# Entering the second feed-forward in four parts of 256 columns instead of two of 512, with fewer idle products

## Chip, cores, metric

The kernel runs on all 8 cores of one Trainium2 chip. The metric is the device time of the slowest core, in microseconds. A profile is one execution; its page and timeline are those of core 7, the slowest.

## What is computed

One layer of a streaming encoder for a prompt of 512 frames and a sample stream of 64 frames, all in float32, with D = 1024 and a hidden width of 2816. The part around the change, cut from the reference:

```python
def rms_norm(x, g):
    y = x32 * lax.rsqrt(jnp.mean(x32 * x32, axis=-1, keepdims=True) + EPS)
    return (y * g)

def swiglu_half(x, pre_g, w_gate, w_up, w_down, post_g):
    h = rms_norm(x, pre_g)
    u = jax.nn.silu(h @ w_gate) * (h @ w_up)
    return x + 0.5 * rms_norm(u @ w_down, post_g)

def run_layer(x, pos, token_mix, ff1, mix, ff2):
    x = swiglu_half(x, *ff1)
    ...
    x = x + rms_norm(merged @ w_out, mix_post_g)
    x = swiglu_half(x, *ff2)
    return x, new_state
```

## The kernel before

**Work per core.** The first feed-forward and the mixer's inputs are computed for the tokens that a core's share needs. From the output projection on, a core works on its own 74 tokens (OWN) only: the products have 74 rows and 512 columns of weights. Float32 values are multiplied in three passes: a high part of both factors, high times low, and low times high (`passes`). Both parts of the weights are made on the core.

**Chunks of weights.** The tail streams the weights in chunks of 128 x 1024: 8 of `out` (w_out), 44 of `gu` (gate and up, 4 to a block of 256 hidden columns, 11 blocks) and 22 of `dn` (down). G0 is the first `gu` chunk. SyncE's queue (`stream_sp`) loads two chunks at a time into a ring of seven slots of two; a slot is loaded anew when DVE has made the low parts of both (`w_lo`). ACT copies a chunk to its high part W_HI (`split_hi`, line 1198), DVE subtracts for its low part W_LO (`split_lo`, 1203). There are five pairs of W_HI and W_LO; PE takes a chunk when W_LO is done (`chunk_ready`), six products for each chunk of `out` or `gu`.

**Order.** Each engine's order is written out by hand, and an engine runs its instructions in that order; semaphores tie the engines together. No scheduler stands between the code and the queues.

**The entrance of the second feed-forward.** After the last product of `out`, ACT takes the squares of the result in PSUM (lines 1882, 1885) and the root (1892); DVE scales the result by the norm weights into SCALED (2184), takes the reciprocal of the root (2186) and writes X2 = SCALED x reciprocal + X1 (2189), in two halves of 512 columns. PE transposes each half in four pieces of 74 x 128 (1665) into PSUM bank 4 or 5. DVE multiplies them by the pre-norm weights into H2, 128 x 296 each (2200); ACT copies H2 to H2_HI (1899); DVE subtracts for H2_LO (2203). The root-mean-square of X2 isn't needed for the products: it is applied behind them, as X2_INV. Ahead of the transposes PE makes six idle products into bank 0 (`keep_busy`, line 451, two records each) and behind them three.

Behind its part of the entrance ACT splits chunks G0+3 and G0+4, squares X2 (1905), splits G0+5, takes the second root, loads the table for Silu and splits G0+6 and G0+7; then comes Silu of block 0 (SG, 1927). DVE makes the low parts in the same order, the reciprocal X2_INV (2209), then U of block 0 (2229). PE runs the four chunks of block 0, three of block 1, the transposes of U (1676), and the fourth chunk of block 1; and so on for all blocks.

In the profile's names numbers are left out: X1 and X2 are X, H2 is H, H2_HI is H_HI, U2 is U, the reciprocals are COLS, and the identity of the transposes appears as FILL.

Of the kernel before, what the change touches and what calls it, by code (L numbers as in the profile page):

```python
# [14 lines left out]
P = 128  # L15
D = 1024
KD = D // P
# [144 lines left out]
def build(nc, a, outs):  # L162
    (o_y, o_kv, o_kr, o_C, o_m) = outs
    ctx = ExitStack()
    with ctx:
# [1492 lines left out]
                    last.then_inc(w_used, 1)  # L1658

        def ffn2_pe(pe):  # L1660
            keep_busy(0, 6)
            for b in range(2):
                pe.wait_ge(o["x2"], b + 1)
                for k in range(b * KD // 2, (b + 1) * KD // 2):
                    last = nc.tensor.transpose(PS[:, 4 + b, k % 4 * OWN:(k % 4 + 1) * OWN], X2[:, k * P:(k + 1) * P],
                                               IDENT[0:OWN, 0:OWN])
                last.then_inc(o["x2_T"], 1)
            keep_busy(0, 3)


            def hidden_turned(g):
                pe.wait_ge(o["ug"], g + 1)
                if g >= 2:
                    pe.wait_ge(o["u_lo"], g - 1)
                for j in range(2):
                    last = nc.tensor.transpose(PS[:, 2 + g % 2, j * OWN:(j + 1) * OWN], U2[:, g % 2, j * P:(j + 1) * P],
                                               IDENT[0:OWN, 0:OWN])
                last.then_inc(o["u_T"], 1)

            for g in range(NBLOCK):  # L1680
                if g >= 2:
                    pe.wait_ge(o["ug"], g - 1)
                for i in range(BLOCK_CHUNKS):
                    c = CHUNK["gu", BLOCK_CHUNKS * g + i]
                    chunk_ready(pe, c)
                    hi, lo = chunk_tiles(c, 2, 2 * GB)
                    for j in range(2):
                        k = 2 * i + j
                        if g == 0 and k % (KD // 2) == 0:
                            pe.wait_ge(o["h2_lo"], 1 + k // (KD // 2))  # L1690
                        for s, (w, x) in enumerate(passes(hi[:, j], lo[:, j], H2_HI[:, k], H2_LO[:, k])):
                            last = nc.tensor.matmul(PS[0:OWN, g % 2, :], x, w, start=k == 0 and s == 0, stop=k == KD - 1 and s == 2)  # L1692
                    last.then_inc(w_used, 1)
                    if i == 2 and g:
                        hidden_turned(g - 1)

            BANK_FIRST = JF - 4
            for k in range(BANK_FIRST):  # L1700
                if k == 2:
                    hidden_turned(NBLOCK - 1)
                if k % 2 == 0:
                    pe.wait_ge(o["u_lo"], k // 2 + 1)
                token_products(pe, CHUNK["dn", k], UT_HI, UT_LO, k, JF - 1)
            pe.wait_ge(o["u_lo"], NBLOCK)
            for b in range(2):
                for k in range(BANK_FIRST, JF):
                    token_products(pe, CHUNK["dn", k], UT_HI, UT_LO, k, JF - 1, (b,))
# [163 lines left out]
            return ap.rearrange("p (k n) -> p k n", n=OWN)  # L1873

        HALVES = (slice(0, 512), slice(512, D))
        TILE_HALVES = (slice(0, KD // 2), slice(KD // 2, KD))
        G0, D0 = CHUNK["gu", 0], CHUNK["dn", 0]

        def result_squares(act, n, last_chunk):
# [14 lines left out]
        def ffn2_act(act):  # L1894
            result_squares(act, 1, CHUNK["out", KD - 1])
            result_root(act, 0, 2, 1, 1.0 / D)
            for b, ks in enumerate(TILE_HALVES):
                act.wait_ge(o["h2"], b + 1)
                nc.scalar.activation(H2_HI[:, ks], H2[:, ks], ACT.Copy).then_inc(o["h2_hi"], 1)
            split_hi(act, G0 + 3)  # L1900
            split_hi(act, G0 + 4)
            for b, half in enumerate(HALVES):

                act.wait_ge(o["sq"], b + 2)
                nc.scalar.activation(YS[:, half], X2[:, half], ACT.Square, accum_out=NORMS[:, 1, b:b + 1]).then_inc(o["sq"], 1)
            split_hi(act, G0 + 5)
            result_root(act, 1, 4, 2, 1.0 / D)
            nc.scalar.activation(WARM[:], EPSC[:], ACT.Silu)

            def hidden_high(g):  # L1910
                act.wait_ge(o["u_T"], g + 1)
                nc.scalar.activation(UT_HI[:, 2 * g:2 * g + 2], by_tile(PS[:, 2 + g % 2, 0:2 * OWN]), ACT.Copy).then_inc(o["u_hi"], 1)

            for g in range(NBLOCK):
                first = G0 + BLOCK_CHUNKS * (g + 1)
                for c in range(first + (2 if g == 0 else 0), first + 2):
                    split_hi(act, c)
                if g:
                    hidden_high(g - 1)
                for c in range(first + 2, first + BLOCK_CHUNKS):  # L1920
                    split_hi(act, c)

                act.wait_ge(w_used, first)
                act.wait_ge(o["h2_lo"], 3)
                if g >= 2:
                    act.wait_ge(o["ug"], g - 1)
                nc.scalar.activation(SG[:, g % 2], PS[0:OWN, g % 2, 0:GB], ACT.Silu, scale=X2_INV).then_inc(o["silu"], 1)
            for c in range(D0 + BLOCK_CHUNKS, D0 + BLOCK_CHUNKS + 2):
                split_hi(act, c)
            hidden_high(NBLOCK - 1)  # L1930
            for c in range(D0 + BLOCK_CHUNKS + 2, D0 + JF):
                split_hi(act, c)
            nc.scalar.activation(WARM[:], EPSC[:], ACT.Sqrt)
            result_squares(act, 2, CHUNK["dn", JF - 1])

            result_root(act, 2, 6, 3, 4.0 / D)
# [236 lines left out]
            for c in range(3):  # L2173
                split_lo(dve, G0 + c)

        def result_dve(dve, i, n, gains, root, inv, added, out, done, scale, eps):

            V = nc.vector
            for b, half in enumerate(HALVES):

                dve.wait_ge(o["sq"], 2 * n + b + 1)
                if b == 0:
                    V.tensor_scalar(NORMS[:, i, 2:3], NORMS[:, i, 0:1], scale, eps, ALU.mult, ALU.add).then_inc(o["part"], 1)
                V.tensor_tensor(SCALED[:, half], PS[0:OWN, 6 + b, :], gains[:, half], ALU.mult).then_inc(o["scaled"], 1)
            dve.wait_ge(roots, root)
            settle(dve, "dve", dve_step, V.reciprocal(inv, NORMS[:, i, 3:4]))
            for b, half in enumerate(HALVES):
                dve.wait_ge(o["scaled"], n + b + 1)
                V.scalar_tensor_tensor(out=out[:, half], in0=SCALED[:, half], scalar=inv, in1=added[:, half], op0=ALU.mult,
                                       op1=ALU.add).then_inc(done, 1)  # L2190

        def ffn2_dve(dve):
            V = nc.vector
            dve.wait_ge(gains_in, 32)
            result_dve(dve, 0, 0, MIX_POST, OUT_ROOT, Y_INV, X1, X2, o["x2"], 1.0 / D, EPS)
            g = GROW["ff2_pre_g"]
            for b, ks in enumerate(TILE_HALVES):
                dve.wait_ge(o["x2_T"], b + 1)
                gain = over(GCOLS[:, g + ks.start:g + ks.stop].rearrange("p (k o) -> p k o", o=1), P, KD // 2, OWN)
                V.tensor_tensor(H2[:, ks], by_tile(PS[:, 4 + b, 0:KD // 2 * OWN]), gain, ALU.mult).then_inc(o["h2"], 1)  # L2200
            for b, ks in enumerate(TILE_HALVES):
                dve.wait_ge(o["h2_hi"], b + 1)
                V.tensor_tensor(H2_LO[:, ks], H2[:, ks], H2_HI[:, ks].bitcast(F32), ALU.subtract).then_inc(o["h2_lo"], 1)
            split_lo(dve, G0 + 3)
            dve.wait_ge(o["sq"], 3)
            V.tensor_scalar(NORMS[:, 1, 2:3], NORMS[:, 1, 0:1], 1.0 / D, EPS, ALU.mult, ALU.add).then_inc(o["part"], 1)
# [9 lines left out]
            for g in range(NBLOCK):  # L2216
                first = G0 + BLOCK_CHUNKS * (g + 1)
                for c in range(first + (g == 0), first + 2):
                    split_lo(dve, c)
                if g:  # L2220
                    hidden_low(g - 1)
                for c in range(first + 2, first + BLOCK_CHUNKS):
                    split_lo(dve, c)

                dve.wait_ge(o["h2_lo"], 3)
                dve.wait_ge(o["silu"], g + 1)
                if g >= 2:
                    dve.wait_ge(o["u_T"], g - 1)
                V.scalar_tensor_tensor(out=U2[:, g % 2], in0=PS[0:OWN, g % 2, GB:2 * GB], scalar=X2_INV, in1=SG[:, g % 2],
                                       op0=ALU.mult, op1=ALU.mult).then_inc(o["ug"], 1)  # L2230
# [2 lines left out]
            hidden_low(NBLOCK - 1)  # L2233
            for c in range(D0 + BLOCK_CHUNKS + 2, D0 + JF):
                split_lo(dve, c)
            result_dve(dve, 2, 2, FF2_POST, DOWN_ROOT, Z_INV, X2, SCALED, o["done"], 4.0 / D, 4 * EPS)


        def mix_pool(pool):
# [225 lines left out]
```

## Time and profile before

| what | value |
|---|---|
| time, median of 3 runs | 616.03 us (615.42 to 617.10) |
| profiled execution, its own time | 617.47 us |
| its span on core 7, from the first to the last instruction | 614.8 us |
| spans of the eight cores | 610.4 to 614.8 us |
| mean granted clock of PE on core 7 | 0.991 |
| busy on core 7: PE, DVE, ACT | 596.7, 518.2, 379.1 us |

The profiled execution lies 1.44 us above the median. The time is 2.7 us more than the longest span: what lies around the first and the last instruction. A share of busy time is an average over the whole run; what a place costs is read from the timeline and the chain of waits there. In the timeline a row gives start, duration, engine, line, instruction and tiles, count of merged instructions, and in square brackets the idle time ahead of it and what ended it. A row of several instructions gives the time from the first's start to the last's end. PEld is PE's weight load, which runs ahead of its matmul.

### The profile page before, as it was taken

The numbers are of one execution on the slowest core, as the hardware profiler recorded it, in microseconds if no ns is written. First come the engines' busy times: TensorE is split into PE (matmuls) and PEld (weight loads), VectorE is DVE, ScalarE is ACT, GpSimd is POOL, SyncE is SP. The second block draws the span as 40 slices with busy tenths as digits, with TensorE's granted clock in tenths as the row PEclk, the third lists the DMA queues.
The fourth block names the chain that finished last, engine by engine and source line by source line (L and its number), as shares of the span: only waits on it lengthen the run. The fifth ranks groups of instructions, "written<-read, shape, count | busy, mean of one in ns | idle before, by whom it ended". The sixth has DMA issues, their size and how long they took to land.

```text
span 614.8 us, 10965 instructions; the slowest of 8 cores (610.4 to 614.8 us)
## 1 busy us (share of the span) xinstructions
PE 596.7 (97%) x4155; PEld 531.0 (86%) x4155; DVE 518.2 (84%) x738; ACT 379.1 (62%) x679; POOL 19.4 (3%) x40
## 2 busy tenths in 40 slices
PE   5999999999999999999999999999999999999996
PEld 4899999999999999999998998987689876666663
DVE  2699999889999998899999989778725777999994
ACT  3467566666666654557566565577733557887874
POOL 4000000000000000000000000300002000000000
PEclk9899999999999999999999999999999999999998
DMA  7342513452524243334424712546532596999990
GB/s 216 92 124 70 137 55 102 121 138 69 138 79 129 70 138 105 102 94 114 116 91 132 267 34 96 162 166 183 167 136 82 164 339 228 277 339 347 350 328 20
DMA packets 68666, 94.00 MB, mean 153 GB/s; under 512 B 2680, under 2 KB 59059, under 8 KB 63752
## 3 DMA queue, kind: packets, MB, share of 16 engines
q1 hardware_dynamic: 67168, 90.37, 46.9%
q0 software_dynamic: 1264, 2.88, 1.6%
q8 instruction: 33, 0.54, 0.4%
q14 instruction: 17, 0.14, 0.1%
q10 hardware_dynamic: 184, 0.06, 0.1%
HBM read 92.65 MB, written 0.65 MB: 152 GB/s over the span
## 4 chain that ended last, share of the span: by engine, by line
PE 87%; DVE 5%; DMA 4%; ACT 2%; issue 1%; SPq 0%; DVEq 0%; ACTq 0%
PE PS L560 49%; PE PS L1692 10%; PE PS L1654 7%; PE PS L1467 4%; PE PS L1398 4%; PE PS L606 3%; DMA X<-in_x_cols 2%; PE PS L1346 2%; PE PS L428 2%; DMA RAW<-in_w_mv 2%; PE PS L1591 1%; DMA RAW<-in_w_uq 1%; DVE W_LO L1203 1%; PE PS L1547 1%; PE PS L1581 1%
## 5 line engine op out<-in xcount | busy, mean ns | idle before, releaser
L560 PE MATMUL PS<-HHI,WQ_HI 128*128 128x256 f32 x560 | 158.5, 283 | 0.0
L560 PE MATMUL PS<-HLO,WQ_HI 128*128 128x256 f32 x560 | 158.5, 283 | 0.0
L560 PE MATMUL PS<-HHI,WQ_LO 128*128 128x256 f32 x560 | 158.5, 283 | 0.0
L662 ACT ACTIVATE WQ_HI<-SB 128x512 fp32r<-128x512 f32 (+1 forms) x128 | 78.4, 613 | 53.4 <-DVE SB L711 31.3
L560 PEld LDWEIGHTS PS<-HHI,WQ_HI 128*128 128x128 f32 x560 | 107.5, 192 | 0.0
L560 PEld LDWEIGHTS PS<-HLO,WQ_HI 128*128 128x128 f32 x560 | 107.5, 192 | 0.0
L560 PEld LDWEIGHTS PS<-HHI,WQ_LO 128*128 128x128 f32 x560 | 107.5, 192 | 0.0
L1203 DVE TENSOR_TENSOR W_LO<-RING,W_HI 128x1024 fp32r<-128x1024 f32 x74 | 87.9, 1218 | 7.9 <-ACT W_HI L1198 7.2
L560 PE MATMUL PS<-UHI,WQ_HI 128*128 128x256 f32 x308 | 87.8, 285 | 1.2 <-DVE ULO L784 0.5
L560 PE MATMUL PS<-ULO,WQ_HI 128*128 128x256 f32 x308 | 87.1, 283 | 0.0
L560 PE MATMUL PS<-UHI,WQ_LO 128*128 128x256 f32 x308 | 87.1, 283 | 0.0
L1198 ACT ACTIVATE W_HI<-RING 128x1024 fp32r<-128x1024 f32 x74 | 75.7, 1054 | 6.7 <-PE PS L1654 6.6
L560 PEld LDWEIGHTS PS<-UHI,WQ_HI 128*128 128x128 f32 x308 | 59.0, 192 | 2.8 <-issue 2.2
L662 ACT ACTIVATE WQ_HI<-RAWP 128x512 fp32r<-128x512 f32 (+1 forms) x96 | 58.1, 606 | 4.7 <-PE PS L560 3.2
L560 PEld LDWEIGHTS PS<-ULO,WQ_HI 128*128 128x128 f32 x308 | 59.1, 192 | 0.0
L560 PEld LDWEIGHTS PS<-UHI,WQ_LO 128*128 128x128 f32 x308 | 59.1, 192 | 0.0
L644 ACT ACTIVATE SNS<-PS 128x256 f32<-128x256 f32 x64 | 24.6, 385 | 47.3 <-PE PS L560 47.2
L697 DVE TENSOR_TENSOR WQ_LO<-SB,WQ_HI 128x1024 fp32r<-128x1024 f32 (+1 forms) x32 | 38.0, 1189 | 11.8 <-ACT WQ_HI L662 11.7
L716 DVE TENSOR_TENSOR SB<-SB,RAWP 128x512 f32<-128x512 f32 (+1 forms) x64 | 42.9, 671 | 0.6
L681 DVE TENSOR_TENSOR WQ_LO<-RAWP,WQ_HI 128x1024 fp32r<-128x1024 f32 (+1 forms) x32 | 37.9, 1186 | 0.8 <-ACT WQ_HI L662 0.7
L711 DVE TENSOR_TENSOR SB<-RAWP 128x1024 f32<-128x1024 f32 (+1 forms) x32 | 37.9, 1185 | 0.0
L690 DVE TENSOR_TENSOR WQ_LO<-SB,WQ_HI 128x1024 fp32r<-128x1024 f32 (+1 forms) x32 | 37.9, 1185 | 0.0
(372 smaller groups left out, 1172.7 us busy)
## 6 DMA issues: line engine op xcount, KB each, us to landing
RING<-in_w_gu SPq DMA_DIRECT2D x22, 1024.0 KB, 9.6
RAWP<-in_w_ff_gate SPq DMA_DIRECT2D x22, 512.0 KB, 5.4
RAWP<-in_w_ff_up SPq DMA_DIRECT2D x22, 512.0 KB, 6.7
RING<-in_w_dn SPq DMA_DIRECT2D x11, 1024.0 KB, 12.9
RAWP<-in_w_ff_down SPq DMA_DIRECT2D x8, 1024.0 KB, 6.4
RING<-in_w_out SPq DMA_DIRECT2D x4, 1024.0 KB, 7.1
RAWP<-in_w_ff_down SPq DMA_DIRECT2D x4, 768.0 KB, 5.5
X<-in_x_cols SPq DMA_DIRECT2D x4, 512.0 KB, 9.1
```

The lines of the kernel that those rows point to most:

```text
L560: last = nc.tensor.matmul(PS[:, bank, 0:HT], w, h, start=i in (P1, P7, P2) and k == 0 and s == 0, stop=k == n - 1 and s == 2, skip_group_c ...
L644: nc.scalar.activation((SNQ[:], SNS[:, 1], SNS[:, 0])[n], PS[:, bank, 0:HT], ACT.Copy).then_inc(f["snap"], 1)
L662: nc.scalar.activation(wide(WQ_HI[:, i], n), src, ACT.Copy).then_inc(f["w_hi"], 1)
L681: nc.vector.tensor_tensor(wides(WQ_LO[:, P2:P4 + 1:2], n), quarter[:, at_[A12]:4:at_[A22] - at_[A12]], wides(WQ_HI[:, P2:P4 + 1:2], n).bit ...
L690: nc.vector.tensor_tensor(wides(WQ_LO[:, P7:P6 + 1], n), wides(SB[:, 0:3:2], n), wides(WQ_HI[:, P7:P6 + 1], n).bitcast(F32), ALU.subtract) ...
L697: nc.vector.tensor_tensor(wides(WQ_LO[:, P5:P3 + 1:2], n), wides(SB[:, 1:4:2], n), wides(WQ_HI[:, P5:P3 + 1:2], n).bitcast(F32), ALU.subtr ...
L711: nc.vector.tensor_tensor(wides(SB[:, 0:2], n), quarter[:, 0:4:3], quarter[:, at_[A21]:at_[A21] + 1].to_broadcast([P, 2, n, P]), ALU.add). ...
L716: nc.vector.tensor_tensor(wide(SB[:, s + 1], n), wide(SB[:, s], n), quarter[:, at_[(A11, A12)[s - 1]]], ALU.add).then_inc(f["s_done"], 1)
L1198: nc.scalar.activation(W_HI[c % NSPLIT][:, 0:n], raw_slot(c), ACT.Copy).then_inc(w_hi, 1)
L1203: nc.vector.tensor_tensor(W_LO[c % NSPLIT][:, 0:n], raw_slot(c), W_HI[c % NSPLIT][:, 0:n].bitcast(F32), ALU.subtract).then_inc(w_lo, 1)
L1654: last = nc.tensor.matmul(PS[0:OWN, 6 + b, :], x, w[:, cols], start=k == 0 and i == 0, stop=k == last_k and i == 2)
L1692: last = nc.tensor.matmul(PS[0:OWN, g % 2, :], x, w, start=k == 0 and s == 0, stop=k == KD - 1 and s == 2)
```

## The change

X2 is written, transposed, multiplied by the norm weights and divided into high and low part in four parts of 256 columns of X2, so of two 128-row tiles (128 x 148), instead of two halves. Each part's transposes have a PSUM bank of their own, 2 to 5 (2 and 3 are used again later for the transposes of U). The semaphores count to four where they counted to two, and X2_INV is the fifth count of `h2_lo` instead of the third. The first group of idle products has five instead of six, the second group is gone. `result_dve` is cut in two: `scaled_result` up to the reciprocal, and `result_part` for one part. The last result at the end of the kernel keeps its two halves, but both wait for the whole of SCALED.

```diff
         def ffn2_pe(pe):
-            keep_busy(0, 6)
-            for b in range(2):
-                pe.wait_ge(o["x2"], b + 1)
-                for k in range(b * KD // 2, (b + 1) * KD // 2):
-                    last = nc.tensor.transpose(PS[:, 4 + b, k % 4 * OWN:(k % 4 + 1) * OWN], X2[:, k * P:(k + 1) * P],
+            keep_busy(0, 5)
+            for i in range(len(X2_PARTS)):
+                pe.wait_ge(o["x2"], i + 1)
+                for j in range(2):
+                    k = 2 * i + j
+                    last = nc.tensor.transpose(PS[:, 2 + i, j * OWN:(j + 1) * OWN], X2[:, k * P:(k + 1) * P],
                                                IDENT[0:OWN, 0:OWN])
                 last.then_inc(o["x2_T"], 1)
-            keep_busy(0, 3)
...
-                        if g == 0 and k % (KD // 2) == 0:
-                            pe.wait_ge(o["h2_lo"], 1 + k // (KD // 2))
+                        if g == 0 and j == 0:
+                            pe.wait_ge(o["h2_lo"], i + 1)
...
-            for b, ks in enumerate(TILE_HALVES):
-                act.wait_ge(o["h2"], b + 1)
+            for i in range(len(X2_PARTS)):
+                ks = slice(2 * i, 2 * i + 2)
+                act.wait_ge(o["h2"], i + 1)
                 nc.scalar.activation(H2_HI[:, ks], H2[:, ks], ACT.Copy).then_inc(o["h2_hi"], 1)
...
-            for b, half in enumerate(HALVES):
-                dve.wait_ge(o["scaled"], n + b + 1)
-                V.scalar_tensor_tensor(out=out[:, half], in0=SCALED[:, half], scalar=inv, in1=added[:, half], op0=ALU.mult,
-                                       op1=ALU.add).then_inc(done, 1)
+            dve.wait_ge(o["scaled"], n + 2)
+
+        def result_part(cols, inv, added, out, done):
+
+            nc.vector.scalar_tensor_tensor(out=out[:, cols], in0=SCALED[:, cols], scalar=inv, in1=added[:, cols], op0=ALU.mult,
+                                           op1=ALU.add).then_inc(done, 1)
...
+            def h2_part(i):
+                dve.wait_ge(o["x2_T"], i + 1)
+                gain = over(GCOLS[:, g + 2 * i:g + 2 * i + 2].rearrange("p (k o) -> p k o", o=1), P, 2, OWN)
+                V.tensor_tensor(H2[:, 2 * i:2 * i + 2], by_tile(PS[:, 2 + i, 0:2 * OWN]), gain, ALU.mult).then_inc(o["h2"], 1)
+
+            def h2_low_part(i):
+                ks = slice(2 * i, 2 * i + 2)
+                dve.wait_ge(o["h2_hi"], i + 1)
                 V.tensor_tensor(H2_LO[:, ks], H2[:, ks], H2_HI[:, ks].bitcast(F32), ALU.subtract).then_inc(o["h2_lo"], 1)
+
+            x2_part(0)
+            x2_part(1)
+            h2_part(0)
+            x2_part(2)
+            h2_low_part(0)
+            h2_part(1)
+            x2_part(3)
+            h2_low_part(1)
+            for i in (2, 3):
+                h2_part(i)
+                h2_low_part(i)
             split_lo(dve, G0 + 3)
```

How the instructions stand on DVE, between the reciprocal of the root and the low part of chunk G0+3. Before (X_152 is X2, X_149 is X1, H_155 is H2):

```order
604 L2186 RECIPROCAL COLS<-NORMS 74x1 [waits roots]
605 L2189 SCALAR_TENSOR_TENSOR X_152<-SCALED,COLS,X_149 74x512 [waits out_scaled,dve_step]
606 L2189 SCALAR_TENSOR_TENSOR X_152<-SCALED,COLS,X_149 74x512 [waits out_scaled]
607 L2200 TENSOR_TENSOR H_155<-PS,GCOLS 128x296 [waits out_x2_T] x2
608 L2203 TENSOR_TENSOR H_LO<-H_155,H_HI 128x296 [waits out_h2_hi] x2
609 L1203 TENSOR_TENSOR W_LO_110<-RING_189,W_HI_109 128x1024 [waits w_hi]
```

On DVE at the same place, of the change (its lines are numbered by the changed kernel):

```order
605 L2192 SCALAR_TENSOR_TENSOR X_152<-SCALED,COLS,X_149 74x256 [waits out_scaled,dve_step]
606 L2192 SCALAR_TENSOR_TENSOR X_152<-SCALED,COLS,X_149 74x256
607 L2207 TENSOR_TENSOR H_155<-PS,GCOLS 128x148 [waits out_x2_T]
608 L2192 SCALAR_TENSOR_TENSOR X_152<-SCALED,COLS,X_149 74x256
609 L2212 TENSOR_TENSOR H_LO<-H_155,H_HI 128x148 [waits out_h2_hi]
610 L2207 TENSOR_TENSOR H_155<-PS,GCOLS 128x148 [waits out_x2_T]
611 L2192 SCALAR_TENSOR_TENSOR X_152<-SCALED,COLS,X_149 74x256
612 L2212 TENSOR_TENSOR H_LO<-H_155,H_HI 128x148 [waits out_h2_hi]
613 L2207 TENSOR_TENSOR H_155<-PS,GCOLS 128x148 [waits out_x2_T]
614 L2212 TENSOR_TENSOR H_LO<-H_155,H_HI 128x148 [waits out_h2_hi]
615 L2207 TENSOR_TENSOR H_155<-PS,GCOLS 128x148 [waits out_x2_T]
616 L2212 TENSOR_TENSOR H_LO<-H_155,H_HI 128x148 [waits out_h2_hi]
```

Six instructions have become twelve, in an order that mixes the parts; the low part of G0+3 follows behind the last of them, as before.

How they stand on PE, between the last product of `out` and the first of `gu`. Before:

```order
3350 L1654 MATMUL PS<-W_LO_112,MT_HI 74x512
3351 L451 MATMUL PS<-FILL 128x256 x6
3352 L1665 MATMUL PS<-FILL,X_152 128x74 [waits out_x2]
3353 L1665 MATMUL PS<-FILL,X_152 128x74 x3
3354 L1665 MATMUL PS<-FILL,X_152 128x74 [waits out_x2]
3355 L1665 MATMUL PS<-FILL,X_152 128x74 x3
3356 L451 MATMUL PS<-FILL 128x256 x3
3357 L1692 MATMUL PS<-W_HI_113,H_HI 74x512 [waits out_h2_lo,w_lo]
```

On PE at the same place, of the change:

```order
3351 L451 MATMUL PS<-FILL 128x256 x5
3352 L1666 MATMUL PS<-FILL,X_152 128x74 [waits out_x2]
3353 L1666 MATMUL PS<-FILL,X_152 128x74
3354 L1666 MATMUL PS<-FILL,X_152 128x74 [waits out_x2]
3355 L1666 MATMUL PS<-FILL,X_152 128x74
3356 L1666 MATMUL PS<-FILL,X_152 128x74 [waits out_x2]
3357 L1666 MATMUL PS<-FILL,X_152 128x74
3358 L1666 MATMUL PS<-FILL,X_152 128x74 [waits out_x2]
3359 L1666 MATMUL PS<-FILL,X_152 128x74
3360 L1692 MATMUL PS<-W_HI_113,H_HI 74x512 [waits out_h2_lo,w_lo]
```

The eight transposes wait in four places instead of two, and all of them still stand ahead of the first product.

On ACT the two copies to H_HI have become four; what follows is the same in the same order. Of the change:

```order
504 L1892 ACTIVATE NORMS<-NORMS 74x1 [waits out_part,out_sq]
505 L1900 ACTIVATE H_HI<-H_155 128x148 [waits out_h2] x4
506 L1198 ACTIVATE W_HI_109<-RING_189 128x1024 [waits w_used,ring_in5]
507 L1198 ACTIVATE W_HI_111<-RING_190 128x1024 [waits w_used,ring_in6]
508 L1906 ACTIVATE YS,NORMS<-X_152 74x512 [waits out_sq] x2
```

The split of G0+3 (W_HI_109) and all behind it stands behind the fourth copy, where it stood behind the second.

## Rows read from the trace of the kernel before

**Rows 1.** The page, part 1: busy time of each engine, share, instructions.

```profile
PE 596.7 (97%) x4155; PEld 531.0 (86%) x4155; DVE 518.2 (84%) x738; ACT 379.1 (62%) x679; POOL 19.4 (3%) x40
```

**Rows 2.** Chain that ended last, in order of time: start us, us, what.

```profile
514.19 0.48 PE PS L1665 x4
...
516.01 9.71 PE PS L1692 x42
...
581.42 27.69 PE PS L1654 x120
```

**Rows 3.** Timeline of DVE, 512 to 531 us.

```profile
512.73 1.41 DVE L2189 SCALAR_TENSOR_TENSOR X<-SCALED,COLS,X 74x512 f32<-74x512 f32 x2
...
514.71 0.47 DVE L2200 TENSOR_TENSOR H<-PS,GCOLS 128x296 f32<-128x296 f32 x1 [0.19 <-PE PS L1665]
515.09 1.07 DVE L2203 TENSOR_TENSOR H_LO<-H,H_HI 128x296 fp32r<-128x296 f32 x2
...
522.56 2.36 DVE L1203 TENSOR_TENSOR W_LO<-RING,W_HI 128x1024 fp32r<-128x1024 f32 x2 [1.18 <-ACT W_HI L1198]
524.84 0.47 DVE L2229 SCALAR_TENSOR_TENSOR U<-PS,COLS,SG 74x256 f32<-74x256 f32 x1
...
529.99 0.47 DVE L2229 SCALAR_TENSOR_TENSOR U<-PS,COLS,SG 74x256 f32<-74x256 f32 x1
```

**Rows 4.** Timeline of ACT at the end of the entrance.

```profile
515.21 0.45 ACT L1899 ACTIVATE H_HI<-H 128x296 fp32r<-128x296 f32 x1 [0.21 <-DVE H L2200]
515.56 1.99 ACT L1198 ACTIVATE W_HI<-RING 128x1024 fp32r<-128x1024 f32 x2
```

**Rows 5.** Busy time by engine: stretch, length, PE, PEld, DVE, ACT, POOL, PEclk, DMA.

```profile
515.70:521.20 5.50, 5.50 (x25) 3.40 (x24) 4.07 (x6) 5.45 (x9) 0.00 (x0) 1.00 0.42 128
```

**Rows 6.** Timeline of PE and PEld, 510 to 532 us.

```profile
510.99 2.75 PE L451 MATMUL PS<-FILL 128*128 128x256 f32 x12
...
513.53 0.33 PEld L1665 LDWEIGHTS PS<-FILL,X 74*128 74x128 f32 x4 [0.20 <-DVE X L2189]
513.57 0.44 PE L1665 MATMUL PS<-FILL,X 74*128 74x74 f32 x4
...
515.69 0.55 PE L1692 MATMUL PS<-W_HI,H_HI 128*74 128x512 f32 x1
...
524.19 0.39 PE L1692 MATMUL PS<-W_HI,H_HI 128*74 128x512 f32 x1
...
525.36 0.35 PEld L1676 LDWEIGHTS PS<-FILL,U 74*128 74x128 f32 x2
525.57 0.29 PE L1676 MATMUL PS<-FILL,U 74*128 74x74 f32 x2
525.66 0.43 PE L1692 MATMUL PS<-W_HI,H_HI 128*74 128x512 f32 x1
...
531.01 0.37 PEld L1676 LDWEIGHTS PS<-FILL,U 74*128 74x128 f32 x2
```

**Rows 7.** Groups by line, whole span: form, count, busy us, mean ns.

```profile
L2229 DVE SCALAR_TENSOR_TENSOR U<-PS,COLS,SG 74x256 f32<-74x256 f32 x11 | 5.2, 474 | 0.0
L2213 DVE TENSOR_TENSOR UT_LO<-PS,UT_HI 128x148 fp32r<-128x148 f32 x11 | 3.3, 300 | 0.0
L1912 ACT ACTIVATE UT_HI<-PS 128x148 fp32r<-128x148 f32 x11 | 3.2, 295 | 11.3 <-PE PS L1676 11.3
```

**Rows 8.** Busy time by engine, core 7, near both ends; PEclk third from last.

```profile
14.00:20.00 6.00, 4.52 (x19) 4.34 (x20) 0.87 (x2) 1.90 (x4) 0.00 (x0) 0.50 0.85 234
...
611.00:612.00 1.00, 0.00 (x0) 0.00 (x0) 1.00 (x2) 0.00 (x0) 0.00 (x0) 0.56 0.00 0
```

**Rows 9.** Busy time by engine, core 2, 21 to 23 us.

```profile
21.00:22.00 1.00, 0.48 (x3) 0.07 (x1) 0.96 (x2) 0.97 (x2) 0.00 (x0) 1.00 0.00 0
22.00:23.00 1.00, 0.50 (x4) 0.53 (x5) 1.00 (x3) 1.00 (x2) 0.00 (x0) 1.00 0.00 0
```

**Rows 10.** Who waited for whom on core 0: us in total, times, longest.

```profile
ACT W_HI L1198 <- DMA RING<-in_w_dn: 1.3, 2, 0.9
```

More of the change, by code:

```diff
@@ L1875, in build @@
         HALVES = (slice(0, 512), slice(512, D))
-        TILE_HALVES = (slice(0, KD // 2), slice(KD // 2, KD))
+        X2_PARTS = [slice(i * 2 * P, (i + 1) * 2 * P) for i in range(KD // 2)]
         G0, D0 = CHUNK["gu", 0], CHUNK["dn", 0]
@@ L1923, in ffn2_act @@
                 act.wait_ge(w_used, first)
-                act.wait_ge(o["h2_lo"], 3)
+                act.wait_ge(o["h2_lo"], len(X2_PARTS) + 1)
                 if g >= 2:
@@ L2174, in mix_dve, with scaled_result @@
                 split_lo(dve, G0 + c)
-        def result_dve(dve, i, n, gains, root, inv, added, out, done, scale, eps):
+        def scaled_result(dve, i, n, gains, root, inv, scale, eps):
             V = nc.vector
@@ L2194, in ffn2_dve, with x2_part @@
             dve.wait_ge(gains_in, 32)
-            result_dve(dve, 0, 0, MIX_POST, OUT_ROOT, Y_INV, X1, X2, o["x2"], 1.0 / D, EPS)
+            scaled_result(dve, 0, 0, MIX_POST, OUT_ROOT, Y_INV, 1.0 / D, EPS)
             g = GROW["ff2_pre_g"]
[L2197 to L2202, printed above, removed]
-                V.tensor_tensor(H2_LO[:, ks], H2[:, ks], H2_HI[:, ks].bitcast(F32), ALU.subtract).then_inc(o["h2_lo"], 1)
+            def x2_part(i):
+                result_part(X2_PARTS[i], Y_INV, X1, X2, o["x2"])
+            def h2_part(i):
[5 more added lines that the diff above has]
+                dve.wait_ge(o["h2_hi"], i + 1)
+                V.tensor_tensor(H2_LO[:, ks], H2[:, ks], H2_HI[:, ks].bitcast(F32), ALU.subtract).then_inc(o["h2_lo"], 1)
+            x2_part(0)
[9 more added lines that the diff above has]
+                h2_low_part(i)
             split_lo(dve, G0 + 3)
@@ L2223, in ffn2_dve @@
                     split_lo(dve, c)
-                dve.wait_ge(o["h2_lo"], 3)
+                dve.wait_ge(o["h2_lo"], len(X2_PARTS) + 1)
                 dve.wait_ge(o["silu"], g + 1)
@@ L2235, in ffn2_dve @@
                 split_lo(dve, c)
-            result_dve(dve, 2, 2, FF2_POST, DOWN_ROOT, Z_INV, X2, SCALED, o["done"], 4.0 / D, 4 * EPS)
+            scaled_result(dve, 2, 2, FF2_POST, DOWN_ROOT, Z_INV, 4.0 / D, 4 * EPS)
+            for half in HALVES:
+                result_part(half, Z_INV, X2, SCALED, o["done"])
         def mix_pool(pool):
```

## The prediction, written before the changed kernel ran

> **What bounds the kernel now.** I read the page first: TensorE (PE) is busy for 596.7 of 614.8 us [rows 1]. Then the chain of waits, in order of time, across the place that is changed. Its rows there are VectorE's (DVE) X2, the transposes, and then PE alone: 42 products, transposes of the hidden block, more products, down to the last 120 at 581.42 [rows 2]. From the first product of the second feed-forward on, PE has no gap, on any of the eight cores. So only two things can move the end here: when PE's first product starts, and whether PE is made to wait afterwards. Times are core 7's, the slowest.
>
> The timeline by engine says what is late for what. X2 is written from 512.73 to 514.14, H2's low part ends at 516.16 [rows 3], the first product starts at 515.69 [rows 6]. That wait is short. The second question matters more, so I followed ScalarE (ACT) and DVE on. ACT finishes H2's high part and starts splitting the fourth weight chunk at 515.56 [rows 4]; from 515.7 it is busy 5.45 of 5.50 us [rows 5], with a root, a table load, squares of X2 and splits in a row. DVE shows who leads: before the low part of the seventh chunk (522.56) it sat idle 1.18 us for ACT. Then follow that chunk's and the next's low parts back to back, and U at 524.84, ending 525.31 [rows 3]. The first transposing load of U starts at 525.36, its matmul at 525.57. A load that was waited for ran 0.04 ahead of its matmul (513.53 and 513.57), so this one had 0.17 us in hand (525.57 - 0.04 - 525.36) [rows 6]. That is all the slack between ACT's work at the entrance and PE. The seventh chunk's low part has a bit more: the pair takes 2.36 with an overlap of 0.08, so the first is done at 523.78, and PE takes it at 524.19.
>
> **The price of the pieces.** X2 by quarters is a form the trace lacks. At 74x512 it takes 0.745 us [rows 3]: two in 1.41, so the second starts 0.08 before the first ends. The nearest of 256 columns is U's, 0.474 [rows 7]; H2 and its low part at 128x148 go by UT_LO's 0.300; the high part by UT_HI's 0.295 [rows 7], which reads PSUM, where H_HI reads SBUF (0.45 at 296 columns [rows 4]); I take 0.33. Hand-offs: DVE to PE 0.05 (513.48 to 513.53), PE to DVE 0.04 to 0.05 (514.67 to 514.71), DVE to ACT 0.03, ACT to DVE 0.03 (514.71 + 0.47 to 515.21; 515.21 + 0.45 to the second low part at 515.69). Two transposes take 0.29 [rows 6].
>
> Two 0.745 for X2 against four 0.474 means a fixed part of 0.745 - 2 x 0.271 = 0.20 us an instruction, paid twice more. The Trainium skill, "VectorE: DVE Perf Modes", section on the TRN2 errata, speaks against the change: each instruction pays a fixed cost, about 150 cycles as measured, and tiles of 512 or more are advised. Worked out from that page as an estimate, a quarter takes (256 + 150) / 0.96 = 0.42 us instead of 0.474, and the delay below would be about 0.2 us smaller. The trace agrees that the fixed part is there, and has it at 0.20 against the page's 0.16.
>
> **The change, step by step.** DVE runs strictly in its new order. X2 parts 0 and 1: 512.73 to 513.20 and 513.12 to 513.60. Transposes of part 0 end 513.57. H2 part 0: 513.62 to 513.92. X2 part 2: 513.84 to 514.31. Low 0: 514.31 to 514.61 (high 0 done 514.28). H2 1: 514.53 to 514.83. X2 3: 514.75 to 515.22. Low 1: 515.22 to 515.52. H2 2: 515.44 to 515.74. High 2 on ACT: 515.77 to 516.10. Low 2: 516.13 to 516.43. H2 3: 516.35 to 516.65. High 3: 516.68 to 517.01. Low 3 ends 517.34.
>
> *First product.* Part 0 is ready at 514.61, but PE's queue holds the transposes of all four parts ahead of it, and the last waits for X2 part 3 at 515.22. The load is at 515.27, its matmul at 515.31, and two transposes hold the stream for 0.09 (525.57 to 525.66 [rows 6]); with 0.05 for the product's own load the first product starts at about 515.45: 0.24 us earlier than 515.69. The later parts are in time: a chunk's six products take 1.38 (524.19 to 525.57), part 3 is needed only at 519.6.
>
> *Fewer idle products.* Six in the first group took 2.75 us (12 records [rows 6]), so one fewer ends 0.46 earlier, near 513.3, just as part 0's transposes come; it removes what would have held them. The three that follow the transposes filled a wait; with them gone nothing is shorter on the path, since PE waits there for X2 or H2_LO anyway. Priced at nothing, as long as the clock stays (a rival below).
>
> *What waits behind.* ACT begins splitting the fourth chunk when high 3 is done. Consecutive ACT instructions overlap by 0.10 (515.66 to 515.56), so at 516.91 instead of 515.56: **1.35 us later**. Nothing in ACT's row up to the seventh chunk can absorb it, since it has no idle time there; the 1.18 us that DVE idled is no cover either, as DVE idled for ACT. So the seventh chunk's low part ends at 525.13, where PE would stand ready at 523.95: PE stalls more than 1 us in front of the seventh chunk (a little of it before the sixth), and U, at 526.66 instead of 525.31, holds the transposes for the rest. The chunk after starts at 525.66 + 1.35 - 0.17 = 526.84. **PE is 1.18 us late**, and the 0.24 of the entrance is inside that, not taken off. What is late next: DVE stays 1.35 late, 0.17 more than PE. The next margins are larger (U of block 1 ends 530.46 [rows 3], its load started at 531.01 [rows 6]), so no more is lost; but PE never runs ahead of its own rate, so none of the 1.18 comes back.
>
> *The rest.* At the end the last result's first half now waits for both SCALED halves, which are done ahead of the reciprocal; nothing. PSUM banks 2 to 5 are free at this time; nothing.
>
> The sum: +1.18 us on the profiled execution's 617.47 us makes 618.65. The median of the runs shown is 616.03 (that execution lies 1.44 above it), so I forecast 617.2. Bounds: the chain from the first X2 part to high 3 has some dozen links of which the durations and hand-offs may each be off by 0.02 us, 0.24 in all, so PE is 0.95 to 1.4 late. Half of the 296-column instruction (0.23 in place of 0.30) is the low end for H2 and its low part: six of them in the chain, 0.4 less, so +0.75. The high end is 0.35 us for each of the same six: +1.5. The likeliest case alone: 616.8 to 617.6.
>
> **The rivals.** *The entrance gains and nothing follows* (ends on the other side). Mechanism: PE starts 0.24 us earlier and the weights keep up. Price: -0.24, so 615.8. It decides if ACT frees itself less than 0.17 us later than now, at 515.7 instead of 516.9; four X2 quarters, six small instructions and two round trips to ACT would have to fit in 1.2 us less. For it: ACT and DVE idle in the first half of the entrance. Against it: ACT's 5.45 of 5.50 [rows 5]. The Trainium skill, "Perfetto Trace Analysis", section "Optimizing Scalar/DVE Operations", has it so: if these engines are not saturated but cause bubbles on others, smaller instructions may let work finish sooner. Here they are saturated right behind. Chance 0.12, with 615.7 to 616.3.
>
> *The clock falls.* PE has only eight transposes between 513.3 and 515.45, where before the three idle products filled. On this core the granted clock fell from 1.00 to 0.50 (2.4 to 1.2 GHz) at 611.1 (a mean of 0.56 over 611 to 612), 2.0 us after the last product, and at 14 to 20 us it stood at 0.50 through 4.5 us of PE work [rows 8]. If it fell here, half of at least 4.5 and at most 6 us is lost, 2.3 to 3.0, less the 0.24: 618.0 to 618.8. For it: 2.0 us. Against it: on core 2 PE was half busy for two microseconds from 21 (0.48 and 0.50) and the clock stayed at 1.00 [rows 9]; the transposes fill about half of their 2.2 us too (4 x 0.29). Chance 0.10.
>
> *The weights' transfers bind.* A ring slot is freed by W_LO, so transfers behind the fourth chunk start up to 1.35 us later, into a stretch where core 0 already waits 1.3 us for in_w_dn without PE noticing [rows 10]. If that cover is gone, PE is late by the full 1.35 or a little more: 617.4 to 617.8. It takes nothing away from the likeliest case and adds 0.2. Chance 0.08. The likeliest has the remaining 0.70.
>
> **How the numbers follow.** 0.3% is 1.85 us, about what a measurement of this kernel can tell. The likeliest case (+0.19%) lies inside that, with scatter of the medians (615.4 to 617.1 here) carrying it beyond in about one of eight. Slower by over 0.3%: 0.70/8 + 0.09 of the clock's 0.10 + 0.01 = 0.18. Faster by over 0.3%: 0.02. Within: 0.80. The range 615.8 to 618.4 takes in the first rival's low end and the clock's nearer part, and leaves about 2 in 10 out.
>
> **What would show it.** In the changed kernel's trace: X2 in four pieces of 0.47; first product 2.7 us after the first X2 piece starts (2.96 now); ACT's fourth split 4.2 us after it (2.83 now); an idle PE of about 1 us in front of the seventh chunk, released by DVE's W_LO, and a shorter one at the transposes of U; then PE without a gap as before to the end. Wrong if the fourth split is less than 0.3 us later, if PE shows no gap at the seventh chunk, or if the granted clock leaves 1.00 between 513 and 525.

## The result, and the profile after

The changed kernel took 617.22 us (median of 20 runs) against 616.04 for the kernel before (20 runs beside it): ratio 1.0018, with a 95% interval from 1.0012 to 1.0025, so about 1.1 us slower. Executions in which the granted clock of a die was disturbed are left out of every ratio, which leaves none of a first measurement of A, B, D and E below (medians of 658.3 to 660.3 us, against 658.4 for the kernel before beside them), so these four were measured once more.

The page's busy times (part 1) answer to [rows 1]. PE does less (four idle products, eight records). The span of the slowest core, now core 4, is 614.8 us as before, by chance of this execution.

```profile
PE 595.4 (97%) x4147; PEld 529.5 (86%) x4147; DVE 518.5 (84%) x744; ACT 379.4 (62%) x681; POOL 19.4 (3%) x40
```

Where the time goes has to be read from a fixed point, as cores reach the entrance at different times. I take the start of the first X2 piece (512.73 on core 7 before, 511.49 on core 4 here). DVE's timeline on core 4, to set against [rows 3]:

```profile
511.49 0.88 DVE L2192 SCALAR_TENSOR_TENSOR X<-SCALED,COLS,X 74x256 f32<-74x256 f32 x2
512.41 0.31 DVE L2207 TENSOR_TENSOR H<-PS,GCOLS 128x148 f32<-128x148 f32 x1
...
513.56 0.47 DVE L2192 SCALAR_TENSOR_TENSOR X<-SCALED,COLS,X 74x256 f32<-74x256 f32 x1
...
514.97 0.31 DVE L2212 TENSOR_TENSOR H_LO<-H,H_HI 128x148 fp32r<-128x148 f32 x1 [0.39 <-ACT H_HI L1900]
515.20 0.30 DVE L2207 TENSOR_TENSOR H<-PS,GCOLS 128x148 f32<-128x148 f32 x1
...
522.77 2.36 DVE L1203 TENSOR_TENSOR W_LO<-RING,W_HI 128x1024 fp32r<-128x1024 f32 x2 [1.18 <-ACT W_HI L1198]
525.05 0.48 DVE L2250 SCALAR_TENSOR_TENSOR U<-PS,COLS,SG 74x256 f32<-74x256 f32 x1
```

ACT's timeline on core 4, against [rows 4]: the fourth copy, then the fourth chunk's split.

```profile
515.54 0.33 ACT L1900 ACTIVATE H_HI<-H 128x148 fp32r<-128x148 f32 x1 [0.60 <-DVE H L2207]
515.77 1.99 ACT L1198 ACTIVATE W_HI<-RING 128x1024 fp32r<-128x1024 f32 x2
```

ACT has no pause from the fourth copy to the split of the seventh chunk: it is busy 6.09 of 6.15 us (stretch, length, then busy time of PE, PEld, DVE, ACT and POOL).

```profile
515.54:521.69 6.15, 5.87 (x27) 3.31 (x25) 4.10 (x6) 6.09 (x11) 0.00 (x0) 1.00 0.42 111
```

PE's timeline on core 4, against [rows 6]: the first product, the first products of the sixth and seventh chunk, the transposes of U, and the eighth chunk.

```profile
514.24 0.44 PE L1692 MATMUL PS<-W_HI,H_HI 128*74 128x512 f32 x1
...
521.64 0.45 PE L1692 MATMUL PS<-W_HI,H_HI 128*74 128x512 f32 x1 [0.28 <-DVE W_LO L1203]
...
524.05 0.45 PE L1692 MATMUL PS<-W_HI,H_HI 128*74 128x512 f32 x1 [0.80 <-DVE W_LO L1203]
...
525.58 0.35 PE L1676 MATMUL PS<-FILL,U 74*128 74x74 f32 x2
525.73 0.43 PE L1692 MATMUL PS<-W_HI,H_HI 128*74 128x512 f32 x1
```

PE starts 2.75 us after X2 (2.96 before), and then waits twice for a weight chunk's low part, which it did on no core at this place before. Products that follow each other without a wait start 0.23 us apart but take about 0.39 each, so the two waits of 0.28 and 0.80 us put PE's stream back by more than they say, by 0.44 and 0.97 us. The eighth chunk starts 14.24 us after X2 (12.93 before): 1.31 us late. DVE's idle 1.18 us ahead of the seventh chunk's low part is as long as before: DVE waits for ACT in the same way, 1.45 us later. The chain in order of time turns off PE at this place and back through ACT, which the chain of before [rows 2] did not. That it steps from PE to ACT at 519.99 isn't a wait, as ACT's busy time above shows:

```profile
514.44 5.55 PE PS L1692 x24
519.99 0.28 ACT NORMS L1892
...
521.69 1.05 ACT W_HI L1198
522.74 0.02 issue
522.77 1.24 DVE W_LO L1203
524.00 0.04 issue
524.05 1.61 PE PS L1692 x6
```

On other cores one of the prediction's signs of being wrong appeared: on cores 0, 2 and 6 the granted clock left 1.00 and fell to 0.50 behind the entrance. Core 0 (X2 at 511.23), busy time by engine in stretches of 1 us (PEclk third from last):

```profile
514.00:515.00 1.00, 1.00 (x6) 0.64 (x6) 0.61 (x4) 0.33 (x1) 0.00 (x0) 0.77 0.02 8
515.00:516.00 1.00, 1.00 (x4) 0.58 (x3) 0.55 (x3) 0.72 (x2) 0.00 (x0) 0.50 0.00 0
...
517.00:518.00 1.00, 1.00 (x4) 0.63 (x3) 0.80 (x1) 1.00 (x3) 0.00 (x0) 0.53 0.00 0
518.00:519.00 1.00, 1.00 (x6) 0.61 (x5) 0.86 (x2) 0.97 (x5) 0.00 (x0) 1.00 0.00 0
```

Those cores start the eighth chunk at 14.22, 14.22 and 14.23, the others at 14.23 and 14.24. In this kernel a fallen clock and a clock that holds give the same time.

### The profile page after: what moved, and what is told of

It reads as the page before. It is cut to its first block, busy times and chain, and to the rows that moved or that the text cites. A ratio compares the mean times of both kernels' runs of the same rounds, so it can differ in the third digit from the quotient of the medians.

```text
span 614.8 us, 10959 instructions; the slowest of 8 cores (611.4 to 614.8 us)
## 1 busy us (share of the span) xinstructions
PE 595.4 (97%) x4147; PEld 529.5 (86%) x4147; DVE 518.5 (84%) x744; ACT 379.4 (62%) x681; POOL 19.4 (3%) x40
## 4 chain that ended last, share of the span: by engine, by line
PE 90%; DVE 5%; DMA 2%; ACT 2%; issue 1%; SPq 0%; DVEq 0%; ACTq 0%
PE PS L560 49%; PE PS L1692 10%; PE PS L1654 7%; PE PS L1467 4%; PE PS L1398 4%; PE PS L606 3%; PE PS L1331 3%; PE PS L1346 2%; PE PS L428 2%; DMA X<-in_x_cols 2%; PE PS L1591 1%; PE PS L1547 1%; PE PS L451 1%; PE PS L1581 1%; PE PS L1571 1%
```

## The experiments

All positions are microseconds from the start of the first X2 piece, read from PE's, ACT's and DVE's timelines of one profiled execution each; "clock fell" counts the cores whose granted clock went to 0.50 behind the entrance. A, B, D and E have two texts of what was expected, one for each measurement of the same edit; the numbers are those of the second. The time after "against" is that of the kernel before, measured beside the kernel in question.

| kernel | first product | squares of X2 on ACT | U ends | eighth chunk, clock kept | eighth chunk, clock fell | ratio to before (95%) |
|---|---|---|---|---|---|---|
| before | 2.96 | 4.73 | 12.58 | 12.86 to 12.93, 8 cores | none | 1 |
| changed | 2.75 | 6.18 | 14.03 | 14.23 to 14.24, 5 cores | 14.22 to 14.23, 3 cores | 1.0018 (1.0012 to 1.0025) |
| A, ACT late alone | 2.96 | 6.14 | 14.00 | 14.18 to 14.21, 8 | none | 1.0013 (1.0003 to 1.0022) |
| B, splits ahead | 2.75 | 4.29 | 12.13 | 12.55 to 12.56, 6 | 14.11 and 14.15, 2 | 0.9996 (0.9983 to 1.0009) |
| C, splits ahead in before | 2.96 | 2.84 | 11.26 | 12.87 to 12.93, 8 | none | 1.0001 (0.9990 to 1.0011) |
| D, first chunk earlier | 2.08 | 6.32 | 14.17 | 14.35 to 14.38, 8 | none | 1.0016 (1.0005 to 1.0028) |
| E, idle products back | 4.20 | 6.44 | 14.28 | 14.48 to 14.51, 8 | none | 1.0023 (1.0011 to 1.0035) |
| F, fewer idle products alone | 2.96 | 4.73 | 12.58 | 12.78 to 12.80, 6 | 14.31, 2 | 1.0000 (0.9990 to 1.0009) |
| G, B with idle products between | 2.76 | 4.29 | 12.14 | 12.55 to 12.56, 8 | none | 0.9993 (0.9984 to 1.0002) |
| H, reordered | 2.09 | 4.53 | 11.48 | 12.01 to 12.07, 8 | none | 0.9980 (0.9971 to 0.9990) |

**A. ACT late, alone.** On the kernel before:

```diff
                 nc.scalar.activation(H2_HI[:, ks], H2[:, ks], ACT.Copy).then_inc(o["h2_hi"], 1)
+            for _ in range(6):
+                settle(act, "act", act_step, nc.scalar.activation(WARM[:], EPSC[:], ACT.Copy))
```

> The kernel before with nothing changed but six small ScalarE instructions (128x1, each waiting for the one before, about 0.23 us each, 1.4 us in all) behind the two copies to H2_HI. If a late ScalarE is the cause: the first product starts as before, 2.96 us after X2, a gap of about 1 us appears ahead of the seventh chunk, and the time is 1.2 us longer, ratio 1.0020 (1.0015 to 1.0024). Rival, ScalarE and VectorE have enough in hand behind the entrance and the loss of the changed kernel is made in PE's queue: no gap, ratio 1.0000.

> The kernel before with six small ScalarE instructions (1.4 us in all) behind the copies to H2_HI, once more, on a chip that holds its clock. If a late ScalarE is the cause: first product at 2.96 us after X2 as before, a gap of about 1 us ahead of the seventh chunk, the eighth chunk at 14.2 instead of 12.93, ratio 1.0020 (1.0015 to 1.0024). Rival, there is enough in hand behind the entrance: no gap, ratio 1.0000.

Measured: 617.40 against 616.34 us, ratio 1.0013 where 1.0020 was expected, which its interval takes in. PE's timeline on core 5, with X2 at 512.03, shows the changed kernel's wait ahead of the seventh chunk, and nothing else of the change:

```profile
524.57 0.45 PE L1692 MATMUL PS<-W_HI,H_HI 128*74 128x512 f32 x1 [0.79 <-DVE W_LO L1203]
...
526.10 0.35 PE L1676 MATMUL PS<-FILL,U 74*128 74x74 f32 x2
```

1.41 us on ACT, with everything else as before, makes PE about 1.3 us late on all eight cores (core 4: 14.20 after 12.93). ACT's lateness alone is enough for the loss.

**B. The splits ahead of the copies.** On the changed kernel, ACT's order only:

```diff
             result_root(act, 0, 2, 1, 1.0 / D)
+            split_hi(act, G0 + 3)
+            split_hi(act, G0 + 4)
             for i in range(len(X2_PARTS)):
                 ...
-            split_hi(act, G0 + 3)
-            split_hi(act, G0 + 4)
```

> The changed kernel with ScalarE's splits of the fourth and fifth weight chunk moved ahead of the four copies to H2_HI, into the 1.8 us in which ScalarE idles there. If ScalarE's late release is the cause: the loss goes. ScalarE then reaches the squares of X2 about 4.5 us after the first X2 piece starts (4.7 in the kernel before, 6.2 in the changed one), PE has no gap ahead of the sixth and seventh chunk, and the time is that of the kernel before, ratio 1.0000, between 0.9994 and 1.0006. The entrance itself loses 0.2 us, since the first copy waits for the second split. Rival, the loss comes from the smaller pieces in PE's own queue, the missing idle products, or the clock: the ratio stays at 1.0018.

> The changed kernel with ScalarE's splits of the fourth and fifth chunk ahead of the copies to H2_HI, on a chip that holds its clock, and without idle products between the transposes. If ScalarE's lateness and the falling clock are two causes of which each hides the other: the cores that keep the clock start the eighth chunk 12.56 us after the first X2 piece, and those whose clock falls at about 14.1. As the slowest core decides, the ratio to before lies between 0.9994 and 1.0018, above that of the version with idle products; the profile's cores show both kinds. If only ScalarE counted: all cores at 12.56, ratio 0.9994.

Measured: 615.77 against 616.24 us. The loss is gone: the interval (0.9983 to 1.0009) lies below that of the changed kernel. Six cores start the eighth chunk at 12.55, 1.7 us earlier than the changed kernel and 0.3 to 0.4 earlier than before; cores 3 and 5, whose clock fell, at 14.11 and 14.15. Two cores of the first measurement had shown the same pair (12.56, and 14.15 behind a fall). Busy time by engine from 3 to 8 us after the start of X2, first core 3, whose clock fell:

```profile
513.56:518.56 5.00, 5.00 (x16) 2.94 (x15) 4.21 (x9) 4.23 (x9) 0.00 (x0) 0.66 0.11 28
```

and core 4, whose clock held:

```profile
512.71:517.71 5.00, 5.00 (x23) 3.12 (x22) 4.21 (x9) 4.23 (x9) 0.00 (x0) 1.00 0.07 15
```

16 products against 23 in 5 us, and DVE and ACT alike to a hundredth. Core 3 had the longest span of this execution (613.8 us, the next 612.3). So the change has two costs that lie beside each other. Both are measured from the 12.55 of a core that has neither: ACT late costs 1.68 us on every core (14.23), the fallen clock 1.56 to 1.60 on some (14.11 and 14.15), and the larger one counts. Of the 1.68, 0.31 to 0.38 are what the entrance had gained on the kernel before. I had expected the first copy to be held by the splits; it wasn't: the two splits end as H2 part 0 is ready, and the entrance lost nothing. That the fallen clock costs time of the whole kernel is not shown: B's ratio, 0.9996, can't be told from G's 0.9993, where the clock holds.

**C. The same on the kernel before.**

> The kernel before with ScalarE's two splits ahead of the copies to H2_HI. U of block 0 would end about 2 us earlier, but PE has no gap there, so nothing moves: first product at 2.96, eighth chunk at 12.8 to 12.95, ratio 1.0000 (0.9995 to 1.0005). Rival, the 0.17 us in hand at U was a small loss: up to 0.1 us back, which no measurement here can tell.

Measured: 616.01 against 616.24 us. U ends 1.3 us earlier (2 were expected) and PE's places don't move. Making ACT earlier gives nothing where PE doesn't wait for it.

**D. PE's products ahead of the last transposes.** On the changed kernel:

```diff
-            for i in range(len(X2_PARTS)):
+            def x2_turned(i):
                 pe.wait_ge(o["x2"], i + 1)
...
+            for i in range(3):
+                x2_turned(i)
...
                     last.then_inc(w_used, 1)
+                    if g == 0 and i == 0:
+                        for n in range(3, 4):
+                            x2_turned(n)
```

> The changed kernel with PE's order changed: the six products of the first chunk stand ahead of the fourth part's transposes. The first product then waits for H2_LO part 0 and not for X2 part 3, and starts 2.05 us after the first X2 piece instead of 2.75. If ScalarE's chain sets the time behind: all of the 0.7 us goes into longer gaps ahead of the sixth and seventh chunk, ratio to before still 1.0018 (1.0012 to 1.0024). Rival, PE's start sets the time: 0.7 us come back, ratio 1.0007.

> The changed kernel with the first chunk's products ahead of the fourth part's transposes, on a chip that holds its clock. The profile on two undisturbed cores had the first product at 2.08 us after the first X2 piece and the eighth chunk at 14.38, against 2.75 and 14.23 in the changed kernel. If ScalarE's chain sets the time: ratio to before 1.0020 (1.0014 to 1.0026) in spite of 0.7 us at PE's start. Rival, PE's start sets the time: 1.0007.

Measured: 617.34 against 616.24 us, ratio 1.0016. PE starts 0.67 us earlier than in the changed kernel, and waits for weights at three places instead of two; core 1's timeline of PE (X2 at 511.05), all waits from the fourth part on:

```profile
517.83 0.46 PE L1695 MATMUL PS<-W_HI,H_HI 128*74 128x512 f32 x1 [0.17 <-DVE W_LO L1203]
521.33 0.45 PE L1695 MATMUL PS<-W_HI,H_HI 128*74 128x512 f32 x1 [0.28 <-DVE W_LO L1203]
523.74 0.45 PE L1695 MATMUL PS<-W_HI,H_HI 128*74 128x512 f32 x1 [0.80 <-DVE W_LO L1203]
```

The eighth chunk even starts 0.14 us later than in the changed kernel (14.37 against 14.23): the last transposes now stand behind six products, and ACT comes to the squares of X2 0.14 later (6.32 against 6.18). When PE starts decides nothing while ACT is late. Here no core's clock fell.

**E. The idle products back.** On the changed kernel, `keep_busy(0, 6)` ahead of the transposes and `keep_busy(0, 3)` behind them.

> The changed kernel with the idle products of before again, six ahead of the transposes and three behind them. The sixth holds part 0's transposes by about 0.3 us, the three hold the first product by about 0.6. If ScalarE's chain sets the time: only the 0.3 us at the head of the chain counts, ratio 1.0023 (1.0016 to 1.0029), and the 0.6 goes into a shorter gap ahead of the seventh chunk. Rival, the missing idle products are what costs (clock, or the start of the products): ratio 1.0000 to 1.0005.

> The changed kernel with the idle products of before (six and three), on a chip that holds its clock. On two undisturbed cores the first product stood at 4.20 us after the first X2 piece (2.75 in the changed kernel) and the eighth chunk at 14.49 (14.23), with the granted clock at 1.00 throughout. If ScalarE's chain sets the time: no core's clock falls, the eighth chunk is at 14.49 on all cores in spite of 1.45 us less at PE's start, ratio to before 1.0024 (1.0017 to 1.0030). Rival, PE's start or the clock sets it: 1.0000 if the clock was the cause, 1.0040 if PE's start was.

Measured: 618.00 against 616.37 us, ratio 1.0023. The clock held on all cores, PE started 1.45 us later than in the changed kernel, and the eighth chunk was only 0.25 later: the sixth idle product holds the first transposes and with them ACT by 0.26 (6.44 against 6.18). The three behind the transposes hold the first product by the remaining 1.2 us (0.6 were expected), and none of it reaches the eighth chunk. The clock is not what makes the changed kernel slower, and PE's start isn't either.

**F. Fewer idle products alone.** On the kernel before, `keep_busy(0, 5)` and no `keep_busy(0, 3)`.

> The kernel before with only its idle products changed as in the change: five in the first group, none behind the transposes. If they have no work to hide: nothing moves, the first product starts 2.96 us after the first X2 piece, ratio 1.0000 (0.9995 to 1.0005). The trace of the changed kernel showed the granted clock at 0.66 on average over 3 to 8 us after the first X2 piece on three of eight cores, hidden there by PE's waits for ScalarE. Rival: the clock falls here too on some of the cores, where nothing hides it; such a core reaches the eighth chunk up to 1.6 us later, and as the slowest core decides, ratio 1.0005 to 1.0025.

Measured: 616.59 against 616.34 us, ratio 1.0000. The clock fell on cores 1 and 5, which reach the eighth chunk 1.52 us later (14.31 against 12.79); core 5 then had the longest span of that execution, 614.5 us against 612.8 for the next. From 3 to 8 us after the start of X2, core 5:

```profile
514.07:519.07 5.00, 5.00 (x15) 2.93 (x16) 3.57 (x6) 4.95 (x9) 0.00 (x0) 0.66 0.28 77
```

Other cores are hit in each profile: 0, 2 and 6 in the changed kernel's, 3 and 5 in B's. The interval reaches to 1.0009, so a loss of up to 0.55 us in the median can't be excluded, and none is shown. What the idle products gave is the clock: with a first group of six and a second of three it held on all eight cores of the kernel before, of A, C and E. They also had a small price, which the six cores that keep their clock show: the first product still starts at 2.96, but the second 0.26 us behind it instead of 0.40, and the eighth chunk at 12.78 to 12.80 instead of 12.86 to 12.93.

**G. B with an idle product each behind the transposes of parts 1 and 2.**

> The changed kernel with ScalarE's splits of the fourth and fifth chunk ahead of the copies to H2_HI, and one idle product each behind the transposes of parts 1 and 2. With both causes gone (ScalarE late, PE's clock falling on some cores), the eighth chunk starts 12.5 to 12.6 us after the first X2 piece on all cores (12.93 before, 14.23 in the changed kernel): 0.3 to 0.4 us less than before, ratio 0.9994 (0.9988 to 1.0000). If only ScalarE counted and the idle products held the transposes: 12.7 to 12.9, ratio 0.9998. Rival, the small pieces themselves cost in PE's queue: ratio 1.0005 or more.

Measured: 615.90 against 616.34 us. All cores keep the clock and start the eighth chunk at 12.55 to 12.56. The ratio, 0.9993, is where it was expected, but its interval includes 1, so a gain on the kernel before is not shown.

**H. A version that beats both.** On the changed kernel, beside D's edit and one idle product between the transposes of parts 1 and 2:

```diff
             result_root(act, 0, 2, 1, 1.0 / D)
+            split_hi(act, G0 + 3)
             for i in range(len(X2_PARTS)):
                 ...
+                if i == 0:
+                    split_hi(act, G0 + 4)
-            split_hi(act, G0 + 3)
-            split_hi(act, G0 + 4)
...
-            split_hi(act, G0 + 5)
+            for c in range(5, 8):
+                split_hi(act, G0 + c)
             result_root(act, 1, 4, 2, 1.0 / D)
```

The splits of G0+6 and G0+7 go out of the loop over the blocks, where they stood, and on DVE the reciprocal X2_INV stands behind the low part of G0+6.

> A version meant to beat both: the four parts, the first chunk's products ahead of the fourth part's transposes, one idle product between the transposes of parts 1 and 2; on ScalarE the fourth chunk's split ahead of the first copy, the fifth behind it, and the splits of the sixth to eighth chunk ahead of the second root and the table load; on VectorE the reciprocal X2_INV behind the seventh chunk's low part. The first product starts 2.05 us after the first X2 piece, U of block 0 ends at 11.7, and the eighth chunk starts at 12.0 instead of 12.93: 0.9 us less than before, ratio 0.9985 (0.9980 to 0.9992). Rival, U is still late since Silu waits for the root behind the splits: the eighth chunk at 12.6, ratio 0.9995.

Measured: 614.91 against 616.34 us, ratio 0.9980 (0.9971 to 0.9990). Its interval is the only one that lies below 1. The eighth chunk starts 0.9 us earlier than before, as expected, and U is ready 0.4 us ahead of its transposes. ACT's timeline on core 5 (X2 at 511.70) shows where the room was: a split in the time in which ACT waited for H2, another between two copies, and the table load behind the splits that DVE needs first. What each of these edits gives by itself was not run.

```profile
511.08 1.04 ACT L1198 ACTIVATE W_HI<-RING 128x1024 fp32r<-128x1024 f32 x1
512.97 0.33 ACT L1909 ACTIVATE H_HI<-H 128x148 fp32r<-128x148 f32 x1 [0.85 <-DVE H L2217]
513.21 1.04 ACT L1198 ACTIVATE W_HI<-RING 128x1024 fp32r<-128x1024 f32 x1
514.15 0.31 ACT L1909 ACTIVATE H_HI<-H 128x148 fp32r<-128x148 f32 x1
...
517.61 2.95 ACT L1198 ACTIVATE W_HI<-RING 128x1024 fp32r<-128x1024 f32 x3
520.46 0.28 ACT L1900 ACTIVATE NORMS<-NORMS 74x1 f32<-74x1 f32 x1
520.75 1.28 ACT L1919 ACT_TABLE_LOAD   x1
```

## Why the prediction held, step by step

- **PE's first product earlier by 0.24.** 0.21 (2.96 to 2.75), for the reason given: it waits for the last part's transposes, not for part 0. D confirms this: with the queue changed it starts at 2.08.
- **The idle products priced at nothing.** The account of the chain, "the transposes, and then PE alone: 42 products", leaves out a row that stands between the two:

```profile
514.67 1.34 PE PS L451 x6
```

  With fewer idle products a core that keeps its clock gains 0.07 to 0.14 us (F). Where ACT is in time, the entrance gains 0.31 to 0.38 us at the eighth chunk (B, G), not 0.24. In the changed kernel ACT's lateness hides this.
- **ACT 1.35 us later.** 1.45. Each link was about a hundredth longer: two quarters of X2 overlap by 0.06 and not 0.08 (0.88 for the pair), H2's piece takes 0.31 where 0.30 was taken. Taken along the dozen links that is the 0.10. The high part from SBUF was 0.33, as taken.
- **No cover on ACT, and 0.17 in hand at U.** The delay went through ACT and DVE without a loss (on core 4 U ends 1.46 later). The transposes of U started 0.26 us after U's end before and start 0.05 after it now, so 0.21 was in hand; and when they are waited for they take 0.15 of PE's stream (525.58 to 525.73) against 0.09. So PE lost 1.46 - 0.21 + 0.06 = 1.31. The two errors, 0.04 and 0.06, nearly cancel. The sum was +1.18 and is 1.31 at the eighth chunk, 1.1 in the time (0.7 to 1.5 by the interval). Its bounds count six H2 and low-part instructions in the chain where its own list has seven: 0.69 and 1.53 instead of 0.75 and 1.5. Likewise 0.70/8 + 0.09 + 0.01 is 0.19, not 0.18.
- **The page on small instructions.** The Trainium skill, "VectorE: DVE Perf Modes", section on the TRN2 errata, has each instruction pay a fixed cost, and with its figure the delay would by estimate have been 0.2 us smaller. The changed kernel's trace has 0.47 for a quarter, where a half took 0.745, so the fixed part is 0.20 here and the row's price was the right one.
- **The entrance gains and nothing follows.** It did not come about. B is this rival with its condition made true: with ACT free in time the early start does come back, on the cores whose clock holds.
- **The clock: this step failed.** I took the clock to stay when the idle products go, and gave its fall a chance of 0.10 and a time of 2.0 to 2.8 us above before. In the changed kernel's profile it fell on three of eight cores. Its price where nothing hides it is 1.52 to 1.60 us (F and B) against the 2.3 to 3.0 taken from [rows 8]: over the 5 us its mean was 0.66, so 1.7 us of the clock were lost. And the prediction does not say how this loss and ACT's meet. In the changed kernel it adds nothing, as PE had 1.69 us of waiting ahead of it in which to be slow (11.49 from the first product to the eighth chunk on core 4, 9.80 in G). The half-busy PE of core 2 [rows 9], from which I argued that the clock would stay, was no guide. That the forecast of the time stood in spite of this is luck: ACT's cost is larger than the fallen clock's by only about 0.1 us. B shows the error.
- **The transfers.** No wait for a transfer appears among PE's or DVE's in the changed stretch; +0.2 for it was not needed. On core 0 ACT's waits for in_w_dn grew from 1.3 to 1.6 us, and PE had no gap there.

A, B, D and E together leave one cause for the change's loss on a core that keeps its clock: ACT is released late. A shows that this is enough, B that without it the loss goes, and D and E that neither PE's start nor the clock makes it. On the cores with a fallen clock two causes are each sufficient. Not settled is what F's kernel loses in the median over many runs.

## What to carry to other kernels

Here cutting an entrance into smaller pieces made the chain to its last piece 1.45 us longer, and what the same engines do behind it started later by that much. Where you cut one, ask first which engine runs without a pause behind the entrance and what little PE has in hand there. Then move work of that engine into the waits that the entrance leaves it; here an earlier start of PE paid only after that. A wait on PE can hide a slower clock: look at the granted clock of every core before calling a removal of idle work free, and again when the wait is gone.

## What the runs showed of the hardware that was not expected

The granted clock went from 1.00 to 0.50 (2.4 to 1.2 GHz) on 3 of 8 cores of the changed kernel and on 2 of 8 in B and F. In the 3 us from the start of X2, ahead of the fall, PE was busy for 1.97 to 1.98 us in the changed kernel and B, and for 1.56 to 1.57 in F, on the cores where the clock fell and on those where it held (core 3 in B: 1.97 from 510.56 to 513.56; core 4, where it held, 1.98). In E it was busy for less, 1.76 to 1.77 us, and the clock held on all eight. Within one kernel the engines' work was the same on both kinds of core, so what PE did in this stretch did not decide it alone. What did is open.
